# A routed-expert layer whose block results are added to the residual rows in memory by the scatter itself

### Which function is being tuned?

```python
# x: (1024 tokens, 1024), float32
x = x + g1 * (mix(x) @ w_out)                       # residual rows, "x1" in the kernel
m = rmsnorm(x, norm2_g) * (1 + sc2) + sh2
# hier_moe: top-1 of 4 groups, then top-2 of the group's 8 experts; each token has 2 of 32 experts
y_k = gate_k * ((silu(m @ w_gate[e_k]) * (m @ w_up[e_k])) @ w_down[e_k])      # k = 0, 1
x = x + g2 * (y_0 + y_1)
out = rmsnorm(x, final_norm_g)
```

### What was edited?

Each block's scatter goes to the residual rows `x1_d` and adds to them. Each scatter waits for the one before it, since both may hit the same row. The buffer `y_d`, the early load of `x1_d`, the matmuls with the identity and the sums on VectorE are gone; the tail loads one row per token from `x1_d` behind the last scatter and normalizes it.

```diff
-            def scatter(b, first):
-                if not first:
-                    pool.wait_ge(scat[b.par], 16 * b.half)
-                pool.tensor_copy(id_now[b.par][:], id_tab[:, bass.ds(b.n + 1, 1)]).then_inc(S["ex_id"], 1)
+            def scatter(b, waited=False):
+                if isinstance(b.n, int) and b.n == 0:
+                    pool.wait_ge(S["x1_out0"], 16 * (NT // 2))
+                    pool.wait_ge(S["x1_out1"], 16 * (NT // 2))
+                elif not waited:
+                    pool.wait_ge(S["scat"], 16 * b.n)
+                pool.tensor_copy(id_now[b.par][:], tok_tab[:, bass.ds(b.n + 1, 1)]).then_inc(S["ex_id"], 1)
...
-                pool.indirect_dma_start(out=y_d, out_offset=bass.IndirectOffsetOnAxis(ap=id_now[b.par][:].bitcast(U32), axis=0),
+                pool.indirect_dma_start(out=x1_d, out_offset=bass.IndirectOffsetOnAxis(ap=id_now[b.par][:].bitcast(U32), axis=0),
                                         in_=y_e[b.par][:], in_offset=None,
-                                        bounds_check=TOPK * SEQ - 1, oob_is_err=False).then_inc(scat[b.par], 16)
+                                        bounds_check=SEQ - 1, oob_is_err=False, compute_op=ALU.add).then_inc(S["scat"], 16)
...
             # VectorE, before it writes y_e
                 if not (isinstance(b.n, int) and b.n < 2):
-                    dve.wait_ge(scat[b.par], 16 * b.half)
+                    dve.wait_ge(S["scat"], 16 * (b.n - 1))
...
             # SyncE, the tail
-            for i in range(2):
-                if i:
-                    sp.wait_ge(scat[0], 16 * (NE // 2))
-                sp.wait_ge(S["lo_done"], first_free + 2 * i)
-                sp.dma_start(fin_x[i][:], x1_rows[i]).then_inc(S[f"fx{i}"], 16)
+            sp.wait_ge(S["moe_done_v"], 1)
             sp.wait_ge(S["moe_done_a"], 1)
             sp.wait_ge(S["moe_done_p"], 1)
...
             for t in range(NT):
-                sp.dma_start(fin_y[t][:], y_rows[t]).then_inc(fin_in[t], 16)
+                sp.dma_start(fin_x[t // 4][:, t % 4, :], x1_rows[t]).then_inc(fin_in[t], 16)
...
             # TensorE, the tail
-            for t in fin_sum:
-                pe.wait_ge(fin_in[t], 16)
-                for h in range(2):
-                    for k in range(TOPK):
-                        mm = pe.matmul(fin_sum[t][:, 512 * h:512 * h + 512], ident[:], fin_y[t][:, k, 512 * h:512 * h + 512],
-                                       start=False, stop=(k == TOPK - 1))
-                mm.then_inc(S["fadd"], 1)
...
             # VectorE, the tail: total(t), the sums for four tiles, is gone
+                dve.wait_ge(fin_in[t], 16)
+                h = fin_x[t // 4][:, t % 4, :]
                 dve.scalar_tensor_tensor(out=fin_y[t][:, 0, :], in0=h, scalar=rstd[:, t:t + 1],
                                          in1=fin_rows[:, 1, :], op0=ALU.mult, op1=ALU.mult).then_inc(S["fout"], 1)
...
+            for t in range(NT):
+                norm(t)
```

More of the change, by code:

```diff
@@ L41 @@
 NB = NE + NOVF + 2
-ALONE = (0, 1, 4, 7)
 NONE = 4096
@@ L314, in layer @@
         b6, b7 = b67[:, 0, :], b67[:, 1, :]
-        fin_sum = {2: main[:, 0, :], 3: main[:, 1, :], 5: lat[:].rearrange("p a n -> p (a n)"),
-                   6: b67[:].rearrange("p a n -> p (a n)")}
         x1_d = nc.dram_tensor("x1_d", [SEQ, D], F32, kind="Internal").ap()
         m_d = nc.dram_tensor("m_d", [SEQ, D], F32, kind="Internal").ap()
-        y_d = nc.dram_tensor("y_d", [TOPK * SEQ, D], F32, kind="Internal").ap()
         g2_d = nc.dram_tensor("g2_d", [1, D], F32, kind="Internal").ap()
@@ L333, in layer @@
             ovs_set ov_mm ov_own ov_ev
-            tok_first ex_tok ex_id ex_gate gath0 gath1 scat0 scat1 tx_done xh_set xl_set silu_e h_set th_done hh_set hl_set
+            tok_first ex_tok ex_id ex_gate gath0 gath1 scat tx_done xh_set xl_set silu_e h_set th_done hh_set hl_set
             y_out unit_used hi_done lo_done
-            fx0 fx1 frow_in fadd fsum moe_done_v fsq fstd fout out_done moe_done_a moe_done_p""".split()
+            frow_in moe_done_v fsq fstd fout out_done moe_done_a moe_done_p""".split()
         S = {n: sem(n) for n in names}
@@ L453, in pair_plan @@
                     for k in range(2)]
-        gath, scat = [S["gath0"], S["gath1"]], [S["scat0"], S["scat1"]]
+        gath = [S["gath0"], S["gath1"]]
         block = ctx.enter_context(nc.Block())
@@ L589, in _ @@
                 sp.nop()
-            first_free = sp.value_load(lo_end[0:1, 0:1], min_val=6 * NE - 2 * RAW + 2, max_val=6 * (NE + NOVF) - 2 * RAW + 2)
-            x1_rows = x1_d.rearrange("(a t p) d -> a p t d", a=2, p=P)
-            for i in range(2):
-                if i:
-                    sp.wait_ge(scat[0], 16 * (NE // 2))
-                sp.wait_ge(S["lo_done"], first_free + 2 * i)
-                sp.dma_start(fin_x[i][:], x1_rows[i]).then_inc(S[f"fx{i}"], 16)
+            sp.wait_ge(S["moe_done_v"], 1)
             sp.wait_ge(S["moe_done_a"], 1)
             sp.wait_ge(S["moe_done_p"], 1)
-            y_rows = y_d.rearrange("(k t p) d -> t p k d", k=TOPK, p=P)
+            x1_rows = x1_d.rearrange("(t p) d -> t p d", p=P)
             out_rows = out[0].rearrange("(t p) d -> t p d", p=P)
             for t in range(NT):
-                sp.dma_start(fin_y[t][:], y_rows[t]).then_inc(fin_in[t], 16)
+                sp.dma_start(fin_x[t // 4][:, t % 4, :], x1_rows[t]).then_inc(fin_in[t], 16)
             for t in range(NT):
@@ L695, in _ @@
             gather(blk(5), False)
-            scatter(blk(0), True)
+            scatter(blk(0))
             gate_col(blk(3), False)
-            scatter(blk(1), True)
+            scatter(blk(1))
             with pool.Fori(0, LOOPS) as i:
@@ L702, in _ @@
                     gather(Block(2 * i + 6 + k, i + 3, k), False)
-                    scatter(Block(2 * i + 2 + k, i + 1, k), False)
+                    scatter(Block(2 * i + 2 + k, i + 1, k))
                     gate_col(Block(2 * i + 4 + k, i + 2, k), False)
             for b in (NE - 2, NE - 1):
-                scatter(blk(b), False)
+                scatter(blk(b))
             more = pool.value_load(n_ovf[0:1, 0:1], min_val=0, max_val=NOVF)
@@ L720, in _ @@
                                                 bounds_check=SEQ - 1, oob_is_err=False).then_inc(gath[b.par], 16)
+                        pool.wait_ge(S["scat"], 16 * b.n)
                         gate_col(b, False)
-                        scatter(b, False)
+                        scatter(b, True)
                     pool.wait_ge(S["tabs_set"], 1)
-                    pool.wait_ge(scat[0], 16 * (NE // 2 + 1 + i))
-                    pool.wait_ge(scat[1], 16 * (NE // 2 + 1 + i))
+                    pool.wait_ge(S["scat"], 16 * (NE + 2 + 2 * i))
                     pool.nop()
                 pool.nop()
-            pool.wait_ge(scat[0], 16 * (NE // 2))
-            pool.wait_ge(scat[1], 16 * (NE // 2))
+            pool.wait_ge(S["scat"], 16 * NE)
             pool.wait_ge(gath[0], 16 * (NE // 2 + 1))
@@ L1108, in _ @@
                 pe.nop()
-            pe.wait_ge(S["moe_done_v"], 1)
-            for t in fin_sum:
-                pe.wait_ge(S[f"fx{t // 4}"], 16)
-                for h in range(2):
-                    pe.matmul(fin_sum[t][:, 512 * h:512 * h + 512], ident[:], fin_x[t // 4][:, t % 4, 512 * h:512 * h + 512],
-                              start=True, stop=False)
-            for t in fin_sum:
-                pe.wait_ge(fin_in[t], 16)
-                for h in range(2):
-                    for k in range(TOPK):
-                        mm = pe.matmul(fin_sum[t][:, 512 * h:512 * h + 512], ident[:], fin_y[t][:, k, 512 * h:512 * h + 512],
-                                       start=False, stop=(k == TOPK - 1))
-                mm.then_inc(S["fadd"], 1)
         @block.scalar
@@ L1436, in _ @@
             for t in range(NT):
[L1437 to L1442, removed]
+                act.wait_ge(fin_in[t], 16)
+                h = fin_x[t // 4][:, t % 4, :]
                 act.activation(fin_y[t][:, 1, :], h, ACT.Square, accum_out=ssq[:, t:t + 1]).then_inc(S["fsq"], 1)
@@ L2119, in _ @@
             dve.memset(marks[:, 3:4], 0.0).then_inc(S["moe_done_v"], 1)
[L2120 to L2128, removed]
             def norm(t):
```

### Where does the old version spend its time?

One profiled execution on the slowest core, in us unless ns is written; L12 is line 12 of the kernel. 1 busy time (PEld: TensorE's weight loads), 2 busy tenths in 40 slices (PEclk: granted clock), 3 DMA queues, 4 the chain that ended last, 5 costly groups with the idle time before them and its releaser, 6 DMA issues.

```text
span 1099.3 us, 13888 instructions
## 1 busy us (share of the span) xinstructions
PE 1038.0 (94%) x4890; PEld 836.8 (76%) x4890; DVE 894.7 (81%) x903; ACT 640.1 (58%) x582; POOL 184.5 (17%) x186
## 2 busy tenths in 40 slices
PE   4898998999998999889999999999999999999966
PEld 2676676688886888878888888888888888888842
DVE  2767689986887446769999999999999999999937
ACT  5758788811113111436767677777777776767714
POOL 0110010000000000022632323231313132322300
PEclk9999999999999999989999999999999999999988
DMA  9820202324736332579999999999999999999449
GB/s 327 287 63 1 77 1 77 115 77 158 247 134 254 125 118 110 207 282 421 424 387 385 385 372 385 375 384 383 378 387 376 386 376 384 384 391 384 178 170 394
DMA packets 73869, 295.38 MB, mean 269 GB/s; under 512 B 12679, under 2 KB 47591, under 8 KB 61544
## 3 DMA queue, kind: packets, MB, share of 16 engines
q1 hardware_dynamic: 64024, 277.54, 66.8%
q0 software_dynamic: 9504, 16.80, 4.0%
q10 hardware_dynamic: 304, 0.57, 0.1%
HBM read 283.33 MB, written 29.36 MB: 284 GB/s over the span
## 4 chain that ended last, share of the span: by engine, by line
PE 62%; DVE 5%; DMA 5%; issue 1%; ACT 1%; SPq 0%; POOLq 0%; DVEq 0%; ACTq 0%
PE lat L741 11%; PE lat L743 11%; PE lat L742 11%; PE main L741 8%; PE main L742 8%; PE main L743 8%; PE main L1030 3%; PE b L1060 1%; DMA fin_y<-y_d 1%; DVE rows L1716 1%; DMA piece<-in_w_in 1%; PE b L913 1%; DMA m_d<-m_row 1%; DVE odd_sum L1716 1%; PE lat L906 1%
## 5 line engine op out<-in xcount | busy, mean ns | idle before, releaser
L1782 DVE TENSOR_TENSOR w_lo<-raw,w_hi 128x2048 fp32r<-128x2048 f32 x192 | 428.7, 2286 | 19.4 <-ACT w_hi L1328 19.4
L1328 ACT ACTIVATE w_hi<-raw 128x2048 fp32r<-128x2048 f32 x192 | 353.5, 1910 | 4.7 <-PE lat L743 4.5
L741 PE MATMUL lat<-w_hi,xT_hi 128*128 128x512 f32 x512 | 206.0, 402 | 2.6 <-DVE xT_lo L2019 2.6
L743 PE MATMUL lat<-w_hi,xT_lo 128*128 128x512 f32 x512 | 200.2, 391 | 0.0
L742 PE MATMUL lat<-w_lo,xT_hi 128*128 128x512 f32 x512 | 199.6, 390 | 0.0
L741 PE MATMUL main<-h_hi,ws_hi 128*128 128x512 f32 x320 | 128.9, 403 | 4.6 <-DVE ws_lo L1732 3.9
L674 POOL DMA_INDIRECT y_d<-y_e,id_now x32 | 67.6, 2112 | 349.4 <-DVE y_e L2034 347.3
L743 PE MATMUL main<-h_hi,ws_lo 128*128 128x512 f32 x320 | 125.2, 391 | 0.0
L742 PE MATMUL main<-h_lo,ws_hi 128*128 128x512 f32 x320 | 125.1, 391 | 0.0
L741 PEld LDWEIGHTS lat<-w_hi,xT_hi 128*128 128x128 f32 x512 | 96.5, 189 | 29.2 <-DVE w_lo L1782 7.7
L743 PEld LDWEIGHTS lat<-w_hi,xT_lo 128*128 128x128 f32 x512 | 96.1, 188 | 21.0
(11 more groups left out here) (310 smaller groups left out, 1545.8 us busy)
## 6 DMA issues: line engine op xcount, KB each, us to landing
raw<-in_exp_w_gate SPq DMA_DIRECT2D x32, 2048.0 KB, 13.0
raw<-in_exp_w_up SPq DMA_DIRECT2D x32, 2048.0 KB, 15.0
raw<-in_exp_w_down SPq DMA_DIRECT2D x32, 2048.0 KB, 14.5
piece<-in_ada_w SPq DMA_DIRECT2D x16, 1024.0 KB, 5.3
piece<-in_w_in SPq DMA_DIRECT2D x10, 1024.0 KB, 6.3
ada_buf<-in_ada_w SPq DMA_DIRECT2D x8, 1024.0 KB, 13.0
fin_y<-y_d SPq DMA_DIRECT2D x8, 1024.0 KB, 12.0
x_all<-in_x SPq DMA_DIRECT2D x2, 2048.0 KB, 11.3
```

The costliest lines, as they stand in the source:

```text
L741: pe.matmul(out_ap, a[0], b[0], start=first, stop=False)
L743: return pe.matmul(out_ap, a[1], b[0], start=False, stop=last)
L1328: act.activation(w_hi[k][:], raw[c.slot][:, UNIT * hf:UNIT * hf + UNIT], ACT.Copy).then_inc(S["hi_done"], 1)
L1782: dve.tensor_tensor(w_lo[k][:], raw[c.slot][:, UNIT * hf:UNIT * hf + UNIT], w_hi[k][:], ALU.subtract)\
```

### How fast was the old version?

| what | value |
|---|---|
| median of the timed runs | 1101.06 us |
| the profiled execution: its own time / its span | 1101.17 us / 1099.3 us |
| busy: PE / DVE / ACT / POOL | 1038.0 / 894.7 / 640.1 / 184.5 us |
| mean granted TensorE clock | 0.982 |
| 950 to 1000 us (inside the loop): PE busy, all queues | 50.00 of 50.00 us, 387 GB/s |
| 1066.0 to 1083.7 us (tail): PE / DVE / ACT busy, all queues | 15.73 / 10.13 / 4.80 of 17.70 us, 376 GB/s |
| 1083.7 to 1099.3 us (tail): PE / DVE / ACT busy, all queues | 7.13 / 10.79 / 6.61 of 15.60 us, 380 GB/s |

### What was expected?

The prediction took the loop as bound by TensorE and the tail by transfers: a tail of 21.8 us instead of some 33.3 saves 11.5, less 1.5 for last scatters and 1 for loop reads, leaving 9: 1092 us, range 1084 to 1160.

### Did it help?

The kernel now needs 0.53% more time.

The changed kernel takes 1106.73 us (median of 9 runs, 1104.93 to 1109.47) against 1101.06 us before: a ratio of 1.0053, 95% interval 1.0036 to 1.0069. It is slower by half a per cent. The profiled execution has a span of 1104.5 us, 5.2 more than before.

A forecast was written before the change was run, and what follows sets the result against it.

The forecast's parts named there:

- The step that failed: Expert loop: a scatter lands 12.1 us behind issue in a 17.9 us block; about 4 us more costs the loop nothing.
- booked 1 us for this: Expert loop: the extra reads made by the adding scatters were estimated to give back 1 us of the saving.
- The rival that was named: Expert loop: scatters half again as long make a block 19.7 us instead of 17.9; about 1146 us; chance of slower 0.38.
- its remark that the queues leave little room: Expert loop, within the rival: queues at 387 GB/s leave little room to hide the longer scatters.
- 21.8 us from the first load behind the last scatter to the end: Tail: 4 first load, 12.8 ScalarE, 1.5 last scaling and 3.5 last store, against some 33.3 us before.
- in 3.2 us rather than 4: Tail: the first 512 KB tile was estimated to load in about 4 us.
- the 12.8 booked: Tail: ScalarE sets the pace at 1.6 us a tile, 12.8 us for eight tiles.
- 3.5 were booked: End of the tail: the last store takes 3.5 us, as in the kernel before.
- 11.5 us less 1.5 for the last scatters: Tail: 11.5 us saved by the new tail, of which an estimated 1.5 goes back to slower last scatters.

### Why was the prediction wrong?

The forecast was 1092 us and faster; measured were 1106.73 us and slower by 0.53%. The range, 1084 to 1160, held the time, but the direction was missed.

**The main cause.** The add makes each scattered row hold its transfer queue about twice as long, the rows lie crowded on a part of the queues, and these queues also bring a share of every expert weight load. The weight loads fell behind (they landed 30 us after issue instead of 14.5), used up the reserve of six buffers after about 250 us of the loop, and then TensorE waited: the expert loop took 551.1 us instead of 540.0. With the add alone taken out of the changed kernel the loop took 539.9 us and the kernel 1094.84 us; with the add kept and the same rows spread evenly over the partitions it took 540.0 us and 1094.90 us. So the gain of the new tail was there all along, and the loop ate it.

The loads' own signals show the crowding. A load raises its semaphore 16 times: in the late loop of the changed kernel the first ten signals came within 9.4 us of issue, as in the kernel before, and the last five after 25 to 31 us instead of 10 to 14; with the rows spread all 16 came within 9.9 us. The whole load was late for the sake of a third of it.

**The step that failed** is "with up to about 4 us more per scatter the chain of scatters still fits into the block, and the loop costs nothing". Its first half was right: a scatter landed in 14.1 us instead of 12.1, well within a block of 17.9 us, and forcing the order of the scatters on the old kernel, without the add, gave 1100.83 us, no slower. Its second half doesn't follow. A transfer that nobody waits for still takes time from the transfers that somebody waits for. The prediction booked 1 us for this; the loop lost 11.1.

**How it could have been sized.** In the trace a 4 KB scatter row held its queue for 0.159 us (median), and with the add 0.327 (mean 0.162 and 0.357, so 0.195 us more). The queue shares give nearly the same: from 7.6% to 11.8% of 16 queues in 490 us is 329 us, over 27 scatters of 64 rows 0.19 us each. Spread over 16 queues, 2048 rows would take 25 us more of each. But 1867 of the rows lie in the lower half of the partitions; if half of the queues serve that half, it is 1867 x 0.195 / 8 = 46 us on each of those. That can't hide where such a queue has, per block of 17.9 us, 24 packets of weights at 0.61 us (14.7), 8 gathered rows and 8 scattered ones at 0.16 (2.5): 17.2 us are spoken for, and with 8 adding rows at 0.36 it is 18.8, an estimate for fully crowded blocks. Once the reserve was gone the scatters of the changed kernel came every 18.7 us on the average (from 773.2 to 1053.5 us, 15 blocks), against 17.9 before. The sum is no exact limit: if the copy of 256 KB per block that was shaped as eight rows fell on eight queues, it would put them at 18.4 us by the same sum, and that run lost no time. Mean rates and shares don't show the crowding: the share of the queues was 0.99 or 1.00 in every kernel from 700 to 900 us, while a plain copy of 256 KB more per block went through at no cost.

The Trainium skill, page "DMA: Bandwidth & Descriptors", section "The descriptor swizzle", says that in a 128-partition transfer engines 0 to 7 write partitions 0 to 63 and engines 8 to 15 the rest, eight partitions each. The run with spread rows agrees with it (landings of the weights 10 us instead of 30 with the same adds). The last scatter, of 87 rows, agrees too, if each signal is taken as one engine's: by the section's list eight engines would have 8 of these rows, six would have 3 or 4, and two none, and its 16 signals came in groups of two, six and eight, after 2.1, 2.5 to 2.6 and 3.1 to 3.2 us in the changed kernel without the add, and after 2.7, 3.8 to 4.4 and 5.3 to 5.7 us with it. Over all 32 blocks the list would give engines 0 to 4 from 242 to 256 rows each, engines 5 to 7 from 190 to 223, and the others at most 53: an estimate from the routing that fits the five late signals. The number of the queue that carried a row is in no profile here.

**The rival that was named** for a slower end, a scatter half again as long that stretches the chain of scatters (1146 us), did not come about. The slowdown took another way, which the prediction touched only in its remark that the queues leave little room.

**The tail.** The prediction expected 21.8 us from the first load behind the last scatter to the end, paced by ScalarE at 1.6 us a tile. It took 25.1 us (1079.4 to 1104.5). The first tile came early, in 3.2 us rather than 4. ScalarE needed only 1.4 us a tile but waited twice more for a load, 0.9 us each, so its eight tiles took 13.1 us, near the 12.8 booked. The term that was too small is the end: the stores behind the last scaling (it ended at 1097.2) took 7.3 us, where 3.5 were booked as in the old tail. Loads and stores shared the queues, and nearly all of the 4.2 MB of output was still to be written when the last load had landed: from 1092.8 us to the end the queues moved 341 GB/s for 11.7 us, 4.0 MB. The chain of waits of the changed kernel shows a load as its longest piece:

```profile
1082.16 10.61 DMA fin_x<-x_d
1092.79 1.16 ACT fin_y L1415 x2
```

In place of 11.5 us less 1.5 for the last scatters, the changed kernel's tail gave 7.6 (8.2 less 0.6); behind plain or spread scatters the new tail was 8.6 to 9.3 us shorter than the old.

### What carries over to other kernels?

Before making a background transfer costlier, ask which queues it uses and what else they bring, not only whether it lands in time. Size it on the most crowded queue: rows of a partly filled block sit in the low partitions, and dealing them out in steps over all partitions cost nothing that showed and made the same program 11.8 us faster (1106.73 to 1094.90 us). Where a trace keeps each signal of a load, look at their spread and not only at the last: ten signals on time and five late point at a crowded part of the queues, which no mean shows. A deep prefetch hides such a debt for a while, so compare the landing time of the prefetched loads early and late in the loop: a rise from one stretch to the next says that the wait is still to come.

### What did the runs show of the hardware?

- A 4 KB row scattered to memory with a float32 add held its queue 0.327 us in the median, against 0.159 for a plain one, and the transfer took 14.1 us to land in a busy loop against 12.1. The last one took 5.7 us against 3.2 in the new tail, and 8.8 against 5.1 in the old. The profile counted no bytes for the read that an add needs: HBM read was 274.94 MB in the changed kernel with and without the add, where reading 2048 rows of 4 KB would be 8.4 MB more.
- A share of 0.99 to 1.00 of the queues did not mean that they were full. At that share they moved 382 GB/s before and 397 with a copy added (800 to 900 us), with no loss of time.
- Where the rows lay in the partitions changed the landing of unrelated weight loads from 30 to 10 us, with the same bytes and the same adds.
- The 16 signals of one 2 MB load came up to 23 us apart (7.6 us for the first, 30.6 for the last, in the changed kernel), and within 2 us of each other when the rows were spread.
